# FFN in-projections as a 2x2x3 block product with eleven products per tile of 128 channels

## What was changed

For each tile the two weight units (gate, up) are cut in two along the 1024 inputs, and the activations into 2 halves of the inputs by 3 thirds of the tokens. This is a product of 2x2 by 2x3 blocks. Seven products give four of the result's blocks (first and middle third, gate and up), and four plain products give the last third. A product has 4 x 3 = 12 matmuls of 352 columns into one PSUM bank. The weights come as eight halves or sums of halves (`Q_...`), four of them sums made by DVE, in a ring of six; the activations come as nine blocks (`X_...`), three of them sums of halves or thirds over all four input tiles and one a difference of thirds, made once per layer. Some products accumulate on a bank that already holds another product's result, after ACT has copied that result out. The hidden tiles are stored to DRAM, and a down-projection stage after all 22 tiles reads them back, multiplies by `rst` (POOL) and splits them. Core of the diff:

```diff
...
+TH = ((0, TS), (TS, 2 * TS), (2 * TS, T))
+X_B21, X_B22, X_T2, X_B23, X_T3, X_T4, X_B11, X_T1, X_B13 = range(9)
+NXO = 27
+Q_A11, Q_A21, Q_S1, Q_A12, Q_S2, Q_S4, Q_S3, Q_A22 = range(8)
+STEP_P1, STEP_G3A, STEP_U3A, STEP_P5, STEP_P2, STEP_G3B, STEP_P6, STEP_P3, STEP_P7, STEP_U3B, STEP_P4 = range(1, 12)
+NSTEP = 11
+LAST_STEP = (STEP_G3A, STEP_U3A, STEP_P5, STEP_G3B, STEP_P6, STEP_P3, STEP_P7, STEP_P4)
+SUM_AT = {Q_S1: 1, Q_S2: 2, Q_S4: 3, Q_S3: 4}
+RING0 = (4, 2)
+def ring(L, j, q):
...
         ob = ctx.enter_context(nc.psum_tensor("ob", [P, 2, 512], F32))
+        ZA = (reg[0][:, 0, 0:TS], reg[1][:, 2, 0:TS])
+        ZB, ZC, ZG = reg[1][:, 0, 0:TS], reg[1][:, 1, 0:TS], reg[0][:, 1, 0:TS]
...
+        def slot_free(eng, L, j, q):
+            n = 8 * j + q
+            if n >= 6:
+                jj, qq = divmod(n - 6, 8)
+                eng.wait_ge(step_full, step_at(L, jj, LAST_STEP[qq]))
+            else:
+                for u in range(U_FFN[L] - 3, U_FFN[L]):
+                    if u % 3 == ring(L, j, q) // 2:
+                        eng.wait_ge(full, LAST[u] + 1)
+        def raw_landed(eng, u):
...
-            if i is not None or u >= 3:
+            v = u - 3
+            if is_in_unit(v):
+                L = 0 if v < U_FFN[1] else 1
+                j, x = divmod(v - U_FFN[L], 2)
+                sp.wait_ge(wq_raw, 4 * (NJ * L + j) + 4)
+                sp.wait_ge(wq_lo, 8 * (NJ * L + j) + (Q_A22 if x else Q_A12) + 1)
...
+                for j in range(NJ):
+                    if j > 0:
+                        store_hid(j - 1)
+                    load(base + 2 * j + 3)
+                    if j == NJ - 1:
+                        load_hid(0)
+                    load(base + 2 * j + 4)
+                    if L == 0 and j == 0:
                         sp.wait_ge(ysum_ok, 1)
...
+                load(D0 + 3)
+                load(D0 + 4)
+                store_hid(NJ - 1)
+                load(D0 + 5)
+                for g in range(NG):
+                    load(D0 + 2 * g + 6)
+                    load_hid(g + 2)
+                    load(D0 + 2 * g + 7)
...
+            def products(L, j):
+                jj = NJ * L + j
+                za, zu = ZA[j % 2], ZU[j % 2]
+                s, n = ((1, 5), (3, 9))[L]
+                r0 = FIRST[down_unit(L, 0, 0)]
+                def product(q, o, out, first, ready):
+                    pe.wait_ge(wq_lo, 8 * jj + q + 1)
+                    w = wq[:, ring(L, j, q)]
+                    for k in range(4):
+                        if j == 0:
+                            pe.wait_ge(xo_ok, NXO * L + ready(k))
+                        for wh, xh in ((0, 0), (0, 1), (1, 0)):
+                            mm = nc.tensor.matmul(out, w[:, wh, k * P:(k + 1) * P], xo[:, o, xh, k, :],
+                                                  start=(first and k == 0 and wh + xh == 0), stop=(k == 3 and wh == 1),
+                                                  skip_group_check=True)
+                    mm.then_inc(step_full, 1)
+                if j == 0:
+                    pe.wait_ge(free, r0 - 1)
+                if j >= 2:
+                    pe.wait_ge(prod_ok, 3 * (jj - 2) + 1)
+                product(Q_A11, X_B11, za, True, lambda k: 3 * k + 1)
+                if j >= 1:
+                    pe.wait_ge(comb_ok, 4 * (jj - 1) + 2)
+                product(Q_A11, X_B13, ZG, True, lambda k: 3 * k + 2)
+                if j >= 2:
+                    pe.wait_ge(prod_ok, 3 * (jj - 2) + 2)
+                product(Q_A21, X_B13, zu, True, lambda k: 3 * k + 2)
+                if j == 0:
+                    pe.wait_ge(free, r0)
+                else:
+                    pe.wait_ge(comb_ok, 4 * (jj - 1) + 3)
+                product(Q_S1, X_T1, ZB, True, lambda k: 3 * k + 3)
+                if j == 0:
+                    pe.wait_ge(sum_ok, SQ0[s] + KD)
+                    for x in range(2):
+                        mm = nc.tensor.matmul(ob[:, x, :], ones[:, :], acc[:, 512 * x:512 * x + 512], start=True, stop=True)
+                    mm.then_inc(st_full, 1)
+                product(Q_A12, X_B21, ZC, True, lambda k: 12 + 2 * k + 1)
+                product(Q_A12, X_B23, ZG, False, lambda k: 12 + 2 * k + 2)
+                if j == 0:
+                    pe.wait_ge(std_ok, n - 1)
+                    nc.tensor.matmul(ob[:, 0, 0:NS], ones[:, :], acc[:, NP_:], start=True, stop=True).then_inc(st_full, 1)
+                pe.wait_ge(part_ok, 3 * jj + 1)
+                product(Q_S2, X_T2, za, False, lambda k: 21)
+                pe.wait_ge(part_ok, 3 * jj + 2)
+                product(Q_S4, X_B22, ZB, False, lambda k: 22 + k)
+                pe.wait_ge(part_ok, 3 * jj + 3)
+                product(Q_S3, X_T3, za, False, lambda k: 26)
+                product(Q_A22, X_B23, zu, False, lambda k: 12 + 2 * k + 2)
+                pe.wait_ge(comb_ok, 4 * jj + 4)
+                product(Q_A22, X_T4, za, False, lambda k: 27)
...
+                for j in range(NJ):
+                    products(L, j)
+                pe.wait_ge(prod_ok, 3 * (NJ * (L + 1) - 1))
+                for g in range(NG):
+                    pe.wait_ge(hid_lo, NJ * L + 2 * g + 2)
...
+            def quad_hi(L, j, q):
+                jj = NJ * L + j
+                if q in SUM_AT:
+                    act.wait_ge(wq_raw, 4 * jj + SUM_AT[q])
+                    src = wqr[:, ring(L, j, q), 1, :]
+                else:
+                    x, half = q in (Q_A21, Q_A22), q in (Q_A12, Q_A22)
+                    slot_free(act, L, j, q)
+                    raw_landed(act, in_unit(L, j, x))
+                    src = raw_half(L, j, x, half)
+                nc.scalar.activation(wq[:, ring(L, j, q), 0, :], src, ACT.Copy).then_inc(wq_hi, 1)
+            def copy_part(L, j, which):
+                jj = NJ * L + j
+                act.wait_ge(step_full, step_at(L, j, (STEP_P1, STEP_P5, STEP_P6)[which]))
+                if which == 1:
+                    act.wait_ge(prod_ok, 3 * jj)
+                    dst, src = u2[:, :], ZB
+                else:
+                    act.wait_ge(conv_ok, jj)
+                    act.wait_ge(hist_ok, 3 * jj)
...
+                for j in range(NJ):
+                    more = j < NJ - 1
+                    if j > 0:
+                        copy_part(L, j, 0)
+                        quad_hi(L, j, Q_S3)
+                        quad_hi(L, j, Q_A22)
+                        copy_part(L, j, 1)
+                        if more:
+                            quad_hi(L, j + 1, Q_A11)
+                            quad_hi(L, j + 1, Q_A21)
+                    copy_part(L, j, 2)
+                    if more:
+                        for q in (Q_S1, Q_A12, Q_S2, Q_S4):
+                            quad_hi(L, j + 1, q)
+                    else:
+                        down_hi(0)
+                        down_hi(1)
+                        hidden_hi(0)
+                        down_hi(2)
+                    silu(j)
+                hidden_hi(1)
+                for g in range(NG - 1):
+                    for x in range(2):
+                        hi_after(act, down_unit(L, g, x))
+                    if g + 2 < NG:
+                        hidden_hi(g + 2)
...
+            def quad_lo(L, j, q):
+                jj = NJ * L + j
+                pool.wait_ge(wq_hi, 8 * jj + q + 1)
+                if q == Q_S2:
+                    pool.wait_ge(wq_raw, 4 * jj + SUM_AT[Q_S4])
+                r = ring(L, j, q)
+                src = wqr[:, r, 1, :] if q in SUM_AT else raw_half(L, j, q in (Q_A21, Q_A22), q in (Q_A12, Q_A22))
+                nc.gpsimd.tensor_tensor(wq[:, r, 1, :], src, wq[:, r, 0, :].bitcast(F32), ALU.subtract).then_inc(wq_lo, 1)
...
+                for j in range(NJ):
+                    quad_lo(L, j, Q_S3)
+                    quad_lo(L, j, Q_A22)
+                    if j < NJ - 1:
+                        for q in (Q_A11, Q_A21, Q_S1, Q_A12):
+                            quad_lo(L, j + 1, q)
+                        history(j)
+                        for q in (Q_S2, Q_S4):
+                            quad_lo(L, j + 1, q)
                     else:
...
+                def quad_sum(j, q):
+                    jj, lo = J0 + j, wqr[:, ring(L, j, q), 1, :]
+                    slot_free(dve, L, j, q)
+                    raw_landed(dve, in_unit(L, j, 0))
+                    raw_landed(dve, in_unit(L, j, 1))
+                    a11, a12 = (raw_half(L, j, 0, x) for x in range(2))
+                    a21, a22 = (raw_half(L, j, 1, x) for x in range(2))
+                    if q == Q_S1:
+                        ins = nc.vector.tensor_tensor(lo, a21, a22, ALU.add)
+                    elif q == Q_S3:
+                        ins = nc.vector.tensor_tensor(lo, a21, a11, ALU.subtract)
+                    elif q == Q_S2:
+                        chain(nc.vector.tensor_tensor(lo, a21, a11, ALU.subtract))
```

(146 more changed lines are left out.)

463 lines of the change are left out of this document (247 added, 216 removed).

## What the kernel has to compute

```python
D_MODEL, D_FF, KF = 1024, 2816, 3

def conv_ffn(h, st, w_in, wc, w_down):
    z = h @ w_in                                      # (tokens, 2 x 2816): gate | up
    g, st_new = causal_dwconv(z[..., :D_FF], st, wc)  # 3 taps, one filter per channel
    return (jax.nn.silu(g) * z[..., D_FF:]) @ w_down, st_new

fp, nfp = conv_ffn(rms_norm(hp, g_ffn[layer]), zf, w_ffn_in[layer], conv_f_w[layer], w_down[layer])
```

## Where the time went without the edit

| what | us |
|---|---|
| median of 3 runs | 2669.47 (2667.81 to 2670.14) |
| profiled execution, span | 2666.3 |
| PE busy | 2615.1 (98%) |
| PE weight loads busy | 2461.4 (92%) |
| DVE busy | 1386.6 (52%) |
| POOL busy | 659.3 (25%) |
| ACT busy | 632.3 (24%) |
| DMA queue 1, share of 16 engines' span | 36.6% |
| in-projection line L626 on PE (8208 matmuls) | 1338.8 |
| down-projection line L677 on PE (3150 matmuls) | 511.4 |

### One profiled run, no edit

The page is one execution under the profiler, slowest core; times in us unless marked ns, Lnnn a source line. Parts: engine busy times, 40 slices in busy tenths (PEclk is TensorE's granted clock), DMA queues, the critical chain, the costliest instruction groups (busy, mean ns, idle before and its releaser), DMA issues.

```text
span 2666.3 us, 41371 instructions
## 1 busy us (share of the span) xinstructions
PE 2615.1 (98%) x17564; PEld 2461.4 (92%) x17564; DVE 1386.6 (52%) x2023; ACT 632.3 (24%) x955; POOL 659.3 (25%) x388
## 2 busy tenths in 40 slices
PE   8999999999999999999999999989999999999997
PEld 8999999999999999987777777769999999999997
DVE  6999764443444444555565555552544444444444
ACT  5111332111111111233333333332311111111112
POOL 1000144332333223331010101123433323333332
PEclk9999999999999999999999999999999999999998
DMA  4111112333332433134344444446454444444411
GB/s 149 40 40 48 43 43 54 111 105 108 111 111 103 158 126 111 68 136 165 133 151 143 154 147 165 144 162 254 174 174 166 167 151 155 152 172 174 174 43 65
DMA packets 94008, 336.72 MB, mean 126 GB/s; under 512 B 22544, under 2 KB 39824, under 8 KB 91408
## 3 DMA queue, kind: packets, MB, share of 16 engines
q1 hardware_dynamic: 93840, 334.20, 36.6%
HBM read 315.88 MB, written 152.25 MB: 176 GB/s over the span
## 4 chain that ended last, share of the span: by engine, by line
PE 95%; DVE 3%; ACT 1%; issue 1%; DMA 0%; DVEq 0%; SPq 0%; ACTq 0%
PE reg L626 50%; PE reg L677 19%; PE reg L903 9%; PE reg L765 3%; PE reg L883 3%; PE ob L939 3%; PE reg L856 1%; PE reg L924 1%; PE ob L924 1%; PE reg L992 1%; PE reg L646 1%; PE reg L979 1%; DVE neg_s L1857 1%; DVE neg_s L1873 1%; PE ob L739 1%
## 5 line engine op out<-in xcount | busy, mean ns | idle before, releaser
L626 PE MATMUL reg<-xs,w_sp 128*128 128x352 f32 x8208 | 1338.8, 324 | 11.3 <-DVE xs L1542 11.0
L626 PEld LDWEIGHTS reg<-xs,w_sp 128*128 128x128 f32 x8208 | 1329.9, 188 | 16.1 <-issue 15.4
L386 POOL TENSOR_TENSOR w_sp<-w_raw,w_sp 128x1024 fp32r<-128x1024 f32 x152 | 370.3, 2437 | 1230.4 <-ACT w_sp L381 1208.3
L677 PE MATMUL reg<-hid,w_sp 128*128 128x352 f32 x3150 | 511.4, 323 | 0.0
L677 PEld LDWEIGHTS reg<-hid,w_sp 128*128 128x128 f32 x3150 | 508.6, 188 | 0.0
L381 ACT ACTIVATE w_sp<-w_raw 128x1024 fp32r<-128x1024 f32 x172 | 182.2, 1059 | 1046.8 <-PE reg L626 611.7
L1553 DVE TENSOR_TENSOR h<-reg,h 128x1056 f32<-128x1056 f32 x199 | 250.1, 1257 | 295.8 <-PE reg L677 233.5
L903 PE MATMUL reg<-xs,w_sp 128*128 128x352 f32 x1512 | 279.5, 332 | 0.4 <-DVE VT L1839 0.4
L1761 DVE TENSOR_TENSOR g<-reg,rst 128x1056 f32<-128x1056 f32 x44 | 55.4, 1259 | 415.1 <-PE reg L626 415.0
L903 PEld LDWEIGHTS reg<-xs,w_sp 128*128 128x128 f32 x1512 | 240.6, 188 | 18.1 <-issue 18.0
L404 POOL TENSOR_TENSOR w_sp<-w_raw,w_sp 128x1024 fp32r<-128x1024 f32 x21 | 50.0, 2382 | 475.8 <-ACT w_sp L399 457.0
(11 more groups left out here) (209 smaller groups left out, 1908.5 us busy)
## 6 DMA issues: line engine op xcount, KB each, us to landing
w_raw<-in_wstream SPq DMA_DIRECT2D x193, 512.0 KB, 3.6
out_sv<-in_cache_v SPq DMA_DIRECT2D x16, 4088.0 KB, 15.2
out_sk<-in_cache_k SPq DMA_DIRECT2D x16, 4088.0 KB, 15.4
kvr<-in_kva SPq DMA_DIRECT2D x16, 2048.0 KB, 8.9
kvr<-in_kvb SPq DMA_DIRECT2D x16, 1536.0 KB, 7.1
wt<-in_wtab SPq DMA_DIRECT2D x16, 512.0 KB, 5.0
h_spill<-h SPq DMA_DIRECT2D x8, 528.0 KB, 2.6
out_kT<-KT SPq DMA_DIRECT2D x8, 528.0 KB, 10.5
```

What stands on the lines that cost most here:

```text
L386: nc.gpsimd.tensor_tensor(w_sp[:, u % 3, 1, :], w_raw[:, u % 3, :], w_sp[:, u % 3, 0, :].bitcast(F32), ALU.subtract).then_inc(w_lo, 1)
L626: mm = nc.tensor.matmul(out[:, t, :], w[:, wh, k * P:(k + 1) * P], xs[:, xh, k, t * TS:(t + 1) * TS], start=(n == 0 and wh + xh == 0), sto ...
L677: mm = nc.tensor.matmul(out[:, t, :], w[:, wh, kk * 512 + m * P:kk * 512 + (m + 1) * P], hid[:, par_g, kk, xh, t * TS:(t + 1) * TS], start ...
```

## Forecast, written ahead of the run

PE was taken to bound the kernel where the change acts. From 2669.5 us, 85.7 off for fewer matmuls, 52 on for edges, 5 on for tight links and 11 off for an old wait gave 2630 us, range 2600 to 2685.

## Timing with the edit

Run time went up by 0.85%.

The changed kernel takes 2692.73 us (median of 4 runs) against 2669.02 us before: ratio 1.0085, 95% interval 1.0069 to 1.0101. It is 0.85% slower. One of its four runs had a granted clock of 0.75 over its whole length and took 3153 us; the ratio leaves it out. The profiled execution took 2687.0 us, with a span of 2685.2 us.

What follows compares the result with a forecast made beforehand.

Steps and rivals of the forecast that it cites:

- 12 x 162.3 ns x 44 tiles is 85.7 us off: Product stage: 144 matmuls per tile become 132, at 162.3 ns each, taking 85.7 us off PE over 44 tiles.
- In the steady part the other engines should fit: Mid-stage: POOL's 11 us and DVE's some 15 us fit a tile's 21.4 us; 5 us allowed for the tightest links.
- The strongest way to slower that was named: Steady tiles: late units, DVE sums and PSUM handovers add 3 us per tile, giving about 2750 us; slower overall had 0.14.
- The down-projection keeps its count: Down-projection: its number of matmuls stays the same; the forecast sum has no term for it.
- The edges cost 52 us: Each layer's first tile, second tile and start of the down stage: new waits, 52 us over both layers.
- 9 us in the first tile of a layer: Layer start: DVE needs about 28 us for activation sums and low parts against 21 us of PE work; some 9 us per layer.
- 10 in the second: Second tile: the 6.55 us reciprocal stands ahead of the taps and next weight sums; some 10 us of wait per layer.
- 7 us per layer: Start of the down stage: it waits for the first pair's scale and split behind the last taps; some 7 us per layer.
- The old 11.0 us wait at layer 1's start goes away: Start of layer 1: an earlier wait of 11.0 us was taken to vanish, 11 us off the forecast.

## Review

### Why the prediction was wrong

The prediction was 2630 us (2600 to 2685) and faster with a chance of 0.82; the kernel takes 2692.73 us and is slower. The main cause: 101 us are gained in mid-stage, and some 120 us are given back in 88 us of new waits, 26 us of matmuls at half the clock beside them and 6 us that fit the pipeline's filling anew behind each wait. These lie at the start of each layer, at its turn to the down-projection, and once per group of the down-projection (a group is the 144 matmuls of a pair of tiles).

- **"12 x 162.3 ns x 44 tiles is 85.7 us off": right, and too small.** A tile went from 23.27 to 20.97 us, 101 us in all. Beside the twelve matmuls that went, each one left costs 158.9 ns, not 161.6.
- **"In the steady part the other engines should fit", with 5 us allowed: right.** The distance of tiles is 20.97 us in both layers, without a wait, under the cache copies too. The strongest way to slower that was named, a steady chain that doesn't close, did not happen. (Its 3 us in each of 44 tiles on top of 2630 would be 2762 us, not about 2750.) The kernel is slower in another way, which had no term.
- **"The down-projection keeps its count": this is the step that failed most plainly.** The count stays, the time doesn't. Before, a pair's two low parts were made at two places. The new stage makes both between the fourth and the fifth block of a group. They take 4.62 us on DVE where 3.3 would fit (two blocks of PE, 5.8 us, less two additions of 1.26), and PE waits 1.24 us in 18 groups. Making them at two places alone took 24 us off (ratio 0.9995 to the kernel before) and removed each of these waits. This is as large as the whole loss of 24 us. The price could be had from the diff and the profile before: a low part there takes 2.36 us by the mean, twice. That mean hides what is at work. A low part takes 1.25 us alone and 3.45 us where it meets POOL's split of a weight unit, in the kernel before as in the changed one, and it then ends 1.1 us behind that split each time. In the kernel before, the longer one stood where PE didn't need it, and with the two places apart each takes 1.25 us.
- **"The edges cost 52 us": near in the waits of the starts, in part by luck, and too small in all else.** For the starts it had 9 us in the first tile of a layer, for the chain of activation sums, and 10 in the second, behind a reciprocal. The waits were 10.2 and 11.8 us in layer 0, 10.3 and 4.5 in layer 1: 37 us in all, 38 forecast. But 7.1 of them have a cause that was not in it: the state stores lay ahead of the third tile's weights in the one queue. With them issued before the stage the kernel took 11 us less (ratio 1.0044). Some 15 us more are the lower clock beside these waits. The turn was put at 7 us per layer, for a scale and a split of the first pair, and is 13 us of idle time plus about 4 us of slower matmuls. That scaling takes 6.73 us beside DVE's taps, the taps take 6.65 us beside it and not 2.6, and the third block waits again, for an addition that stands behind the second pair's low parts.
- **"The old 11.0 us wait at layer 1's start goes away": wrong.** That wait is in the first 60 us of the kernel and is still there with 9.7 us. A sum of waits over the whole span doesn't say where a wait lies.
- **The clock had no term.** After the waits the granted clock reads 0.80 to 0.86 of full speed in the two slices around the turn and as low as 0.56 in slices of the start, so part of the matmuls there ran at the lower of the two levels, 1.2 GHz and not 2.4. This is worth 26 us in all: 15 at the starts, 8 at the turns and 3 just ahead of layer 0's start.

Windows of PE around layer 0's turn in the changed kernel (window, us, PE busy and count, granted clock, share of the DMA engines, GB/s):

```profile
840.00:860.00 20.00, 20.00 (x128) 1.00 0.19 63
860.00:880.00 20.00, 10.46 (x66) 0.86 0.53 202
880.00:900.00 20.00, 16.30 (x80) 0.80 0.16 54
900.00:920.00 20.00, 20.00 (x126) 1.00 0.55 202
```

With the right places the sum comes out. Each loss is read here together with its slower clock: 53 us at the starts, 6 us in the output projection ahead of layer 0, 34 us at the turns, and 26 us at the group borders, where a group takes 24.73 us and took 23.3 with the low parts at two places. Against 101 us of gain this is +18 us, and the spans differ by 19.

What the runs did not settle is whether the turn can be shortened without less work. Another order of the same work, with the first pair's low part ahead of the last tile's taps, gave nothing (ratio 1.0119); leaving out the first pair's scaling and a reciprocal, on top of the low parts at two places and the early stores, gave 18 us, part at the turns and part in the second tiles. Nor did a run take the clock's loss away without the waits. The low parts at two places and the early stores, together with that other order, give 2656.7 us, ratio 0.9963, so the block product itself was worth having, for a tenth of what it frees on PE.

### What to carry to other kernels

A change that takes work from the bounding engine in a steady loop should be priced by the loop and, separately, by each place where the loop is entered and left: here 44 tiles gained 101 us and two entries, two exits and 18 group borders took back more. Where a stage is moved, read its order anew even if its count is the same: two operations in a row on an engine off the path stop PE as soon as they exceed the time that its two regions give. Price an operation by what runs beside it at its new place, not by a mean: the low part's mean of 2.36 us was made of 1.25 and 3.45. And look at what lies in the same DMA queue ahead of the first loads of a new stage.

### What was unexpected of the hardware

- **DVE and POOL hold each other up.** DVE's two taps of 1024 columns with both tensors in SBUF take 2.6 us in mid-stage, where POOL has nothing to do, 6.65 us beside a POOL without gaps, and 4.61 us with part of POOL's work left out; one of 32 columns takes 0.24 and 2.27 us. A low part of 1056 columns takes 1.25 us alone and 3.45 us beside POOL's split of a weight unit. Four low parts of 352 columns took 7.33 us, and 2.2 us with POOL's last additions for the norm left out. Operations that read PSUM kept their 1.26 us throughout. The Trainium skill ("SBUF — State Buffer", the section "SBUF: two separate sides") says that the port pair of the two engines is an exclusive lock, held for a whole instruction, that a DVE operation in a two-port mode needs it too, as does one with two SBUF inputs, this only against a POOL operation that reads SBUF, and that the loser blocks fully. The traces agree in this: with POOL's work left out the longer times fall, the additions that read PSUM are spared, and the 3.45 us low part ends 1.1 us behind POOL's split beside it.
- **The fp32 sum of two SBUF tensors.** The 512-column weight sum takes 0.68 to 0.69 us where POOL doesn't hold it up, and 2.43 us at the start where it does. The Trainium skill ("VectorE: DVE Perf Modes", the section on the TRN2 errata) gives 691 ns for this length; the trace agrees.
- **Matmuls became a little cheaper.** In mid-stage a 352-column matmul costs 158.9 ns where twelve in a row go to one PSUM bank and equal weights serve at most two in a row, and 161.6 ns before, where three in a row go to three banks with equal weights. Both kernels load weights once per matmul. This is 16 of the 101 us. Which of the two differences does it wasn't tried.
